# Attention and ConvFFN layer on eight cores: other layout and order of the first loads, zeroed unseen rows, another placement of blocks

## What was changed

The first chunk and `xw` come from arrays in which each of the four pieces lies contiguous in DRAM. The queries' chunk of step 2 is loaded between the halves of `xt`. In a core's `xt` and `xnat` the rows behind its last token are zeros, and so each core has its own copy of them. Core c works on block `BLOCK_OF[c]`, so that early and late blocks are neighbours.

```diff
--- before.py
+++ after.py
@@ -142,13 +142,17 @@
     return i + 1 if i < LOCALS else LOCALS + 2 * (i + 1 - LOCALS)
 
 
+
+BLOCK_OF = [0, 7, 1, 6, 2, 5, 3, 4]
+
+
 def tokens_of(core):
-    t0 = core * OWN
+    t0 = BLOCK_OF[core] * OWN
     return np.concatenate([np.arange(t0, t0 + OWN), np.arange(t0 - HALO, t0)])
 
 
 def window_of(core):
-    t0 = core * OWN
+    t0 = BLOCK_OF[core] * OWN
     return np.concatenate([tokens_of(core), np.arange(t0 - HALO - BACK, t0 - HALO)])
 
 
@@ -203,7 +207,7 @@
     mean2, mean4 = (np.tile(np.eye(P // n), (n, n)) / n for n in (2, 4))
     tab = [halves(rows[:OWN])]
     tab += [halves(every(v, OWN)) for v in (ln_g[0], ln_b[0], ln_g[1], ln_b[1])]
-    tab += [quarters(t) if core else np.zeros((P, CW)) for t in (rows[OWN:], every(ln_g[0], HALO), every(ln_b[0], HALO))]
+    tab += [quarters(t) if BLOCK_OF[core] else np.zeros((P, CW)) for t in (rows[OWN:], every(ln_g[0], HALO), every(ln_b[0], HALO))]
     tab += [mean2, eye - mean2, mean4, eye - mean4, np.broadcast_to([0.0, EPS], (P, 2))]
     return np.concatenate(tab, axis=1).astype(np.float32)
 
@@ -222,7 +226,7 @@
 T_ALL = T_M0 + WIN
 
 
-def layer(nc, weights, xt_in, xnat_in, xw_in, key_tab, core_tab, conv_in, norms_in, ident_in, out):
+def layer(nc, first_in_order, weights, xt_in, xnat_in, xw_in, key_tab, core_tab, conv_in, norms_in, ident_in, out):
     es = ExitStack()
     with es:
         def sb(name, shape, dt=F32, scope=es):
@@ -445,13 +449,13 @@
 
             def load(n):
                 wait_free(n)
-                sp.dma_start(slot(n), weights[n]).then_inc(chunk_in[PLAN[n][0]], 16)
+                sp.dma_start(slot(n), weights[n - 1]).then_inc(chunk_in[PLAN[n][0]], 16)
 
             quarter = CHUNK // QUARTERS
             for q in range(QUARTERS):
                 ks, cs = slice(2 * q, 2 * q + 2), slice(q * quarter, (q + 1) * quarter)
-                sp.dma_start(xw[:, ks, :], xw_in[:, ks, :]).then_inc(first_in[q], 16)
-                sp.dma_start(slot(0)[:, cs], weights[0, :, cs]).then_inc(first_in[q], 16)
+                sp.dma_start(xw[:, ks, :], xw_in[q]).then_inc(first_in[q], 16)
+                sp.dma_start(slot(0)[:, cs], first_in_order[q]).then_inc(first_in[q], 16)
             for n in range(1, AT["k", 2]):
                 load(n)
             sp.dma_start(coretab[:, :], core_tab).then_inc(core_tab_in, 16)
@@ -460,7 +464,9 @@
                 load(n)
             for half in range(2):
                 sp.dma_start(xnat[:, 2 * half:2 * half + 2, :], xt_in[:, 2 * half:2 * half + 2, :]).then_inc(xt_loaded[half], 16)
-            for n in range(AT["q", 2], AT["q", LOCALS + 1]):
+                if half == 0:
+                    load(AT["q", 2])
+            for n in range(AT["q", 2] + 1, AT["q", LOCALS + 1]):
                 load(n)
             sp.dma_start(keytab[:, :, :], key_tab).then_inc(key_tab_in, 16)
             for n in range(AT["q", LOCALS + 1], AT["q", LOCALS + 2]):
@@ -479,8 +485,8 @@
             n = CHUNKS - 1
             wait_free(n)
             half = CHUNK // 2
-            sp.dma_start(slot(n)[:, 0:half], weights[n, :, 0:half]).then_inc(last_half_in, 16)
-            sp.dma_start(slot(n)[:, half:], weights[n, :, half:]).then_inc(chunk_in[PLAN[n][0]], 16)
+            sp.dma_start(slot(n)[:, 0:half], weights[n - 1, :, 0:half]).then_inc(last_half_in, 16)
+            sp.dma_start(slot(n)[:, half:], weights[n - 1, :, half:]).then_inc(chunk_in[PLAN[n][0]], 16)
             sp.wait_ge(final_ready, 1)
             for half in range(2):
                 sp.dma_start(out[:, half * S:(half + 1) * S], z[half * OWN:(half + 1) * OWN, :]).then_inc(stored, 16)
@@ -1451,9 +1457,9 @@
 
     rows_of = x[0]
     shared = {
-        "w": np.stack([chunk(what, c) for what, c in ORDER]),
-        "xt": rows_of.reshape(KEYS, RES, KT, P).transpose(3, 2, 1, 0).reshape(P, RES, D),
-        "xnat": rows_of.reshape(KEYS, RES, D),
+
+        "first": chunk(*ORDER[0]).reshape(P, QUARTERS, CHUNK // QUARTERS).transpose(1, 0, 2),
+        "w": np.stack([chunk(what, c) for what, c in ORDER[1:]]),
         "key_tab": key_tables().reshape(P, 2, S),
         "conv": np.concatenate([conv_w[0].reshape(CONV * FT, P), conv_b[0].reshape(FT, P)]).T,
         "ident": np.eye(P, dtype=np.float32),
@@ -1464,14 +1470,18 @@
     maps = []
     for core in range(CORES):
         win = padded[window_of(core) + HALO + BACK]
-        own = {"xw": win.reshape(WIN, KT, P).transpose(2, 1, 0), "core_tab": core_tables(core),
+
+        seen = np.where(np.arange(S)[:, None] <= tokens_of(core).max(), rows_of, np.float32(0))
+        own = {"xt": seen.reshape(KEYS, RES, KT, P).transpose(3, 2, 1, 0).reshape(P, RES, D),
+               "xnat": seen.reshape(KEYS, RES, D),
+               "xw": win.reshape(WIN, QUARTERS, KT // QUARTERS, P).transpose(1, 3, 2, 0), "core_tab": core_tables(core),
                "norms": norm_tables(core, win[:ROWS], ln_g[0], ln_b[0])}
         maps.append(shared | {n: np.ascontiguousarray(a) for n, a in own.items()})
 
     nc = bacc.Bacc("TRN2", target_bir_lowering=False, num_devices=1)
-    names = ("w", "xt", "xnat", "xw", "key_tab", "core_tab", "conv", "norms", "ident")
+    names = ("first", "w", "xt", "xnat", "xw", "key_tab", "core_tab", "conv", "norms", "ident")
     args = [nc.dram_tensor(f"in_{n}", maps[0][n].shape, F32, kind="ExternalInput").ap() for n in names]
     out = nc.dram_tensor("out", (OWN, D), F32, kind="ExternalOutput").ap()
     layer(nc, *args, out)
     r = run_bass_kernel_spmd(nc, [{f"in_{n}": m[n] for n in names} for m in maps], core_ids=list(range(CORES)))
-    return np.concatenate([r.results[c]["out"] for c in range(CORES)])[None]
+    return np.concatenate([r.results[BLOCK_OF.index(b)]["out"] for b in range(CORES)])[None]
```

## The program it belongs to

```python
qkv = (h @ w_in).reshape(B_, S_, N_GROUPS, 3, HEADS_PER_GROUP, HEAD_DIM)   # 3 groups, 8 heads of 128
q = rotary(qkv[:, :, :, 0], cos, sin) * (HEAD_DIM ** -0.5)
k = rotary(qkv[:, :, :, 1], cos, sin)
v = qkv[:, :, :, 2]
for g, (window, dilation) in enumerate(((128, 1), (512, 4), (2048, 16))):
    o, lse = dilated_window_group(q[:, :, g], k[:, :, g], v[:, :, g], window, dilation)
w = jax.nn.softmax(jnp.stack(lses, axis=0), axis=0)
o = jnp.sum(w[..., None] * jnp.stack(outs, axis=0), axis=0)
y = o.reshape(B_, S_, ATTN_OUT_WIDTH) @ w_out
x = layer_norm(ALPHA * x + y, ln_g[0], ln_b[0])
# ConvFFN: up projection to 2 x 2816, causal depthwise convolution of width 3 on the gate, silu, down projection
x = layer_norm(ALPHA * x + conv_ffn(x), ln_g[1], ln_b[1])
```

## Baseline

| what | value |
|---|---|
| three runs | 338.74, 338.93, 355.58 us; median 338.93 |
| profiled execution, its own time / span of the slowest core (2) | 339.21 / 337.3 us |
| spans of cores 0 to 7 | 334.3, 336.5, 337.3, 336.9, 336.4, 334.3, 335.1, 336.1 us |
| busy: TensorE, VectorE, ScalarE, GpSimd | 319.8 (95%), 205.3, 118.5, 87.6 us |
| granted TensorE clock, 0 to 300 us / 300 to 337 us | 1.00 / 0.95 of full speed |
| HBM read, mean rate | 84.58 MB, 252 GB/s |
| rate at 12 to 20, 20 to 50, 50 to 60 us | 335, 331, 336 GB/s |
| TensorE waits for loads / for other engines | 8.7 / 3.0 us |
| low parts of `xt` on GpSimd | 38.06 to 47.5 us |

### Profiler output for the unedited kernel

One profiled execution on the slowest core, in us unless ns is written; L12 is line 12 of the kernel. 1 busy time (PEld: TensorE's weight loads), 2 busy tenths in 40 slices (PEclk: granted clock), 3 DMA queues, 4 the chain that ended last, 5 costly groups with the idle time before them and its releaser, 6 DMA issues.

```text
span 337.3 us, 6491 instructions; the slowest of 8 cores (334.3 to 337.3 us)
## 1 busy us (share of the span) xinstructions
PE 319.8 (95%) x2745; PEld 266.4 (79%) x2745; DVE 205.3 (61%) x355; ACT 118.5 (35%) x222; POOL 87.6 (26%) x49
## 2 busy tenths in 40 slices
PE   3899899999999999999999999999999999999991
PEld 2899767888788878888889988888658977887751
DVE  0264675979886975997598652222447775555244
ACT  1223645253215614251534732222711843333110
POOL 0011674282936393466622000000010000000001
PEclk9999999999999999999999999999999999999997
DMA  6999999998633336070619999999999999999101
GB/s 109 355 313 325 328 345 338 339 342 309 238 109 140 148 103 215 36 248 14 239 59 281 340 343 336 332 346 343 344 356 322 341 315 344 335 342 339 69 2 31
DMA packets 13004, 85.25 MB, mean 253 GB/s; under 512 B 1584, under 2 KB 2224, under 8 KB 3376
## 3 DMA queue, kind: packets, MB, share of 16 engines
q1 hardware_dynamic: 12976, 84.85, 75.2%
HBM read 84.58 MB, written 0.26 MB: 252 GB/s over the span
## 4 chain that ended last, share of the span: by engine, by line
PE 63%; issue 23%; DMA 11%; DVE 1%; POOL 0%; SPq 0%; POOLq 0%; ACT 0%; DVEq 0%
DMA ring<-in_w 11%; PE bank L540 9%; PE bank L542 9%; PE bank L541 9%; PE bank L688 5%; PE bank L696 2%; PE bank L630 2%; PE bank L631 2%; PE bank L632 2%; PE bank L764 2%; PE bank L511 2%; PE bank L564 2%; PE bank L565 2%; PE bank L563 2%; PE bank L675 2%
## 5 line engine op out<-in xcount | busy, mean ns | idle before, releaser
L1103 DVE TENSOR_TENSOR ring_low<-ring,wh 128x1024 fp32r<-128x1024 f32 x34 | 58.8, 1765 | 24.3 <-ACT wh L929 24.2
L929 ACT ACTIVATE wh<-ring 128x1024 fp32r<-128x1024 f32 x50 | 50.3, 1048 | 11.6 <-DMA ring<-in_w 11.3
L540 PE MATMUL bank<-xth,wh 128*128 128x512 f32 x128 | 51.9, 405 | 0.0
L541 PE MATMUL bank<-xtl,wh 128*128 128x512 f32 x128 | 50.5, 394 | 0.0
L542 PE MATMUL bank<-xth,ring_low 128*128 128x512 f32 x128 | 50.4, 394 | 0.0
L1391 POOL TENSOR_TENSOR ring_low<-ring,wh 128x1024 fp32r<-128x1024 f32 x16 | 46.3, 2912 | 13.0 <-ACT wh L929 13.0
L1405 POOL TENSOR_TENSOR krot<-krot 128x512 f32<-128x512 f32 x16 | 23.8, 1490 | 45.7 <-DVE krot L1131 45.7
L950 ACT ACTIVATE p<-p,stats 128x128 f32<-128x128 f32 (+1 forms) x24 | 9.9, 413 | 55.6 <-DVE stats L1162 55.5
L542 PEld LDWEIGHTS bank<-xth,ring_low 128*128 128x128 f32 x128 | 24.0, 188 | 6.1
L540 PEld LDWEIGHTS bank<-xth,wh 128*128 128x128 f32 x128 | 24.0, 188 | 5.9 <-issue 0.8
L541 PEld LDWEIGHTS bank<-xtl,wh 128*128 128x128 f32 x128 | 24.1, 188 | 5.0
(11 more groups left out here) (183 smaller groups left out, 632.9 us busy)
## 6 DMA issues: line engine op xcount, KB each, us to landing
ring<-in_w SPq DMA_DIRECT2D x47, 1024.0 KB, 16.5
later<-in_w SPq DMA_DIRECT2D x24, 1024.0 KB, 17.8
xnat<-in_xt SPq DMA_DIRECT2D x2, 1024.0 KB, 25.1
xnat<-in_xnat SPq DMA_DIRECT2D x1, 2048.0 KB, 17.0
norms<-in_norms SPq DMA_DIRECT2D x1, 1921.0 KB, 17.2
ring<-in_w SPq DMA_DIRECT2D x4, 256.0 KB, 8.1
ring<-in_w SPq DMA_DIRECT2D x2, 512.0 KB, 25.9
xw<-in_xw SPq DMA_DIRECT2D x4, 196.0 KB, 6.5
```

What stands on the lines that cost most here:

```text
L540: mm(o, high[:, k, cs], xth[:, k, :], start=k == 0, stop=False)
L541: mm(o, high[:, k, cs], xtl[:, k, :], start=False, stop=False)
L929: act_(wh[m % SPLITS][:, hs], slot(n)[:, hs], ACT.Copy).then_inc(high_ready, 1)
L1103: tt(slot_low(n)[:, hs], slot(n)[:, hs], wh[m % SPLITS][:, hs].bitcast(F32), ALU.subtract).then_inc(low_dve, 1)
```

## Measured

About level: a run takes 0.3% less time than it did.

The changed kernel took 338.24 us (median of 20 runs), the one before 340.31 us on the same chips (20 runs). Without them the medians are 339.28 and 338.22 us, and the ratio is 0.997 (95% interval 0.9956 to 0.9984): about 1.0 us faster.

A forecast was written before the change was run, and what follows sets the result against it. TensorE was taken to bound the kernel, with the weight stream setting the pace before 51 us. 338.9 us less the head start of 1.5 gave 337.4 us, with 334.8 to 339.6 us expected 8 times in 10.

The forecast's parts named there:

- The stream of loads sets the pace until 51 us: Before 51 us the weight stream sets TensorE's pace; almost all its explainable idle time lies there, first waits 5.26 and 1.79 us.
- The reordering gives back nearly all that it takes: Third queries' chunk lands 3.1 us sooner, its 1.29 us wait goes, but TensorE waits at the fifth queries' chunk instead.
- The way to slower that the prediction feared: Second half of x^T arrives 3.1 us later, delaying low parts, strided keys and next split chunks; all on the path, 342.0 us.
- Zeros and permutation: nothing: Zeroed rows and the block permutation change no count of bytes or columns, so they were given nothing.
- The stream's head start: Contiguous pieces put the load stream ahead by about 1.5 us, taken from 338.9 us as the lasting gain.
- the gap of 1.79 us: TensorE's wait for the second piece of the first chunk, said to be what can go on the slowest core.
- The granted clock is 1.00 almost throughout: TensorE's granted clock was read as full almost throughout, so zeros and permutation were given nothing.

## Afterwards

### Why the prediction was partly right and partly wrong

**The main cause.** The kernel became 1.0 us faster because its first chunk of weights now loads as contiguous pieces, and with it the whole stream of loads starts sooner; the order, the zeros and the placement gave nothing that could be measured. Before, the first chunk was read in four quarters whose rows of 2 KB lie 8 KB apart in memory. In the profiled executions of four kernels that read it so, 15 of 32 cores loaded at only 114 to 131 GB/s over the first 10 us, with a median span of 337.0 us; the other 17 had 183 to 207 GB/s and 335.1 us. In five kernels that read it in contiguous pieces, all 40 cores had 196 to 214 GB/s, median span 334.9 us. Seven of the eight cores were a slow starter at least once. The time is that of the slowest core, and in all four kernels this was a slow starter. With the first chunk alone in pieces the kernel took 0.9958 of its time (0.9943 to 0.9973); with the local x^T alone 1.0005; with the chunk in an array of its own but strided 0.9988 (0.9973 to 1.0002), and four of its eight cores still started slowly. Why strided rows start slowly on some cores and not on others stays open.

**"The stream of loads sets the pace until 51 us": right.** From the first strided matmul on, a core needs 283.4 us whatever came before it. On core 2 that matmul started 2.8 us sooner after the change and the span was 2.8 us shorter, although its first keys ended 4.8 us sooner: the stream paced it, not TensorE's own work.

**"The reordering gives back nearly all that it takes": right.** Loading the third queries' chunk earlier, and nothing else, measured 0.9997 (0.9979 to 1.0015). The wait for the third queries' chunk went and its time turned up as idle ahead of the fifth. The way to slower that the prediction feared, x^T's low parts ending 3.1 us later, did not come: in that run they ended 1.0 us later, and the first strided matmul started at 54.20 instead of 53.92 us.

**"Zeros and permutation: nothing": not contradicted.** Pieces and order without them measured 0.9954 (0.9926 to 0.9982), the whole change 0.997 (0.9956 to 0.9984). They were not run alone.

**The stream's head start, "about 1.5 us", as the whole gain: this step failed.** It is the one term of the sum, and it was read from one core, from the gap of 1.79 us between its first two pieces. On that core, core 2, the head start was 2.8 us, but the kernel won only 1.0 us. Two things were wrong with it.

First, its size on a slow starter. The slow loading also held back everything queued behind it: issuing the fourth piece took 2.56 us before and 0.43 after on core 2, the next chunks were issued 2.1 us sooner, and the stream was 2.8 us ahead. The measure to read was the bytes of the first 10 us, 129 against 210 GB/s: 0.81 MB, at 335 GB/s 2.4 us (an estimate from these rates).

Second, one core's head start is not the kernel's. The four cores that started well before the change have spans that are shorter by 0.6, 1.3 and 0.7 us and longer by 0.8. The typical core went from 335.9 us (464 cores, in the runs of the kernel before that were taken beside the experiments) to 334.5 (152 cores after). The slowest of eight gains less than the core that was slowest before, since another takes its place: in the profiled executions core 2 with 337.3 us before, core 1 with 337.2 after.

**"The granted clock is 1.00 almost throughout": it holds before, but a term for a fall is missing.** The prediction used it to give the zeros and the permutation nothing, and allowed nothing for the clock elsewhere. In the profiled execution after the change, TensorE's clock fell to half on core 1 behind a stretch in which it was busy for 1.10 of 3 us, and 16 matmuls took 5.33 us instead of 3.64. That made core 1 the slowest; the next took 335.6 us, so there the fall cost the kernel 1.6 us. In 11 of 19 runs after the change, the slowest core was one with a mean clock of 0.989 or less; the 15 such cores took 336.3 us in the median, the typical core 334.5.

That the change brings these falls is not shown. They are more frequent in the whole change (15 of 152 cores at 0.989 or less, against those 464 cores of the kernel before, of which 13 were; the two sets were not taken side by side), but in the other four kernels with a contiguous first chunk it was 6 of 144. In the profiles a fall in the first 60 us stands on 4 of 40 cores with the chunk contiguous and on 2 of 32 with it strided. Among profiled cores without such a fall, the slowest of each kernel took 335.6 to 336.2 us with the chunk contiguous and 336.2 to 338.0 with it strided. How the missing part of the gain divides between the falls and the other spread of the cores stays open.

**The forecast.** 337.4 us against 338.24 measured, in the range of 334.8 to 339.6. That it came so near is partly luck: a head start that was priced too low on its core stood against what other cores took back. The gain was forecast at 1.5 us and measured at 1.0, and the ratio of the forecast, 0.9955, lies just outside the measured interval.

### What to carry to other kernels

Look at the rates of the first microseconds of every core, not of one: two kinds of core with the same program mean a cost that can be removed, and a maximum over eight cores pays it nearly always (in all four profiled kernels with the strided chunk, the slowest core was a slow starter). Lay out the first loads so that each is one contiguous block, as TensorE waits for them with nothing else to do: here the weights' chunk gave all of the gain. The order of the loads behind them was worth nothing here (0.9997), where a queue that is always full set the pace. Then find the first instruction behind which all cores take equally long; only what moves it counts. And do not take one core's gain for the kernel's: ask which core is the slowest afterwards.

### What the runs showed of the hardware

- With quarter rows of 2 KB at a pitch of 8 KB the first loads ran at two rates, 114 to 131 or 183 to 207 GB/s over the first 10 us, and which core had which changed from one profiled kernel to the next. The same bytes in as many packets (13004 on core 2 in the whole kernel, before and after), but contiguous, never had the low one on 40 cores. Why a core falls into it was not found out. The Trainium skill, "DMA: Bandwidth & Descriptors", section "Latency and other measured facts", reports for copies of tiles of 128 by 16 KiB that much larger row pitches slow them down (207 GB/s at 512 KiB, 164 at 2 MiB, 103 at 4 MiB), and advises to pad the pitch or to lay the tiles out contiguously. That contiguous loads are safe agrees with these runs; such pitches are not tested here.
- The local x^T, in rows of 1,568 bytes at a pitch of 6,272, did not matter (1.0005).
- TensorE's granted clock fell from 1.00 to 0.50 on 6 of 72 cores in the first 60 us, each time behind a wait of 1.40 to 3.21 us, while a wait of 2.89 us on another core left it at 1.00. One fall cost 1.7 us on 16 matmuls (5.33 against 3.64 us).
- On core 2 of the kernel before, matmuls of 128x196 took 2.98 us for eight in the first keys (0.37 us each) and 5.47 us for 32 in the next keys (0.17 us each), while the granted clock of both stretches is recorded as 1.00. Whether the record is wrong there or something else doubled the time was not settled.
